# A hybrid attention layer on eight cores: squares of the transposed input for the first norm, four key units ahead of the queries, first transfers in slots of their own

## The chip, the cores and the metric

The kernel runs on all eight cores of one Trainium2 chip, each with the same weights and 64 of the 512 tokens as its own output. The time is device microseconds of the slowest core, the median of several runs. Each core has TensorE (matmul), VectorE, ScalarE, GpSimd and the DMA queue that SyncE feeds; each engine works through its own list in order and waits on semaphores of the others.

## What is computed

The reference, cut to the part around the change (then follow a cross-attention, a gated MLP with a convolution, and a last norm):

```python
a = rmsnorm(x, g_mix)                      # x * rsqrt(mean(x*x) + eps) * g, 512 tokens x 1024
proj = a @ w_in                            # q_f, k_f, v_f, f_logit (8), q_m, k_m, v_m
log_f = log_sigmoid(f_logit + b_forget)    # (8 heads, 512 tokens)
c = cumsum(log_f, axis=-1)
s = q_t . k_s * dh**-0.5 + c[t] - c[s]     # causal; softmax, times v     (8 "FoX" heads)
# the other 8 heads: block-sparse attention with ALiBi; then both through w_out, added to x
```

## The kernel before

Every core computes keys and values of all 512 tokens, but queries, scores and everything behind them only for its own 64 tokens and 2 carried ones. Most matmuls run in a split form: an operand is rounded to its high part by ScalarE, VectorE forms the low part (original minus high), and three products (low by high, high by low, high by high: `mm3`, line 1523) add up in a PSUM bank. All big data come as one stream of entries of 512 KB (128 x 1024 float32) in the order of `RING` (line 106): `xT` (x transposed, four entries of two k tiles), `xs` (x by rows, four entries, only for the sums of squares), `w` (chunks of weights), `ms`, `mT` (the same of the memory). SyncE issues them in that order (line 616) into slots; a slot is free when the entry in it has been cut or used. Eight "raw" slots serve the opening; further ones (kinds T, K, V, S, G, F, M, L, P) open later as other tiles end.

The first group's chunks are ordered by `KQ_ORDER` (line 66): K0, K1, K2, four query chunks (used unsplit, in float32), K3; chunks 8 to 11 are its values. TensorE's order at the start (line 1659): 16 warm-up matmuls on zeros; for each of the eight k tiles two products with the forget gate's weights (`wf`, 8 columns, high and low) and three of K0; then K1, K2, "RX" (the turn of r, line 1687), the four query chunks (line 1684, 1558), K3, V0 (the first value unit), QT (the turn of the scaled queries, line 1644), V1, V2, then S0 (the first score step, line 1584), alternating with further value units.

r is the inverse rms of all tokens. ScalarE squares the `xs` entries with a sum along the row (line 768), VectorE makes r from the five columns (`inv_rms`, line 563) and spreads it over 128 columns (line 1122), TensorE turns it into a row, ScalarE copies it to `r_row` (line 831). Each K unit is scaled by `r_row` on VectorE (line 1141, "K"), rounded by ScalarE (line 855) and its low half made by VectorE (line 1130, "KL").

The steps of ScalarE and VectorE around this are one list written by hand in `first_steps` (line 213), `EW_STEPS`; each of the two engines goes through it and does its part of each step. "W" c is the rounding (ScalarE, line 555) and the cut (VectorE, line 561) of chunk c. The forget gate has four steps: C0 (VectorE, line 1202: gate sums, times r, plus bias), C1 (ScalarE, line 835: Abs, Exp, Ln), C2 (VectorE: subtraction and scan), C3 (ScalarE and VectorE: high and low half of c). "QS" (line 1231) scales the queries into `q_tok`, which QT needs. Before, the list of the first group was: RX, K0, K1, KL0, KL1, W7, K2, W8, KL2, W9, C0, QS, C1, K3, KL3, V0, C2, QT, C3, V1 and so on. V0's first four k tiles need chunk 8 cut, its last four chunk 9 (line 1538); S0 needs QT's halves and c's low half.

GpSimd makes masks and biases once the constants have landed (line 671 to 696).

Of the kernel before, what the change touches and what calls it, by code (L numbers as in the profile page):

```python
# [65 lines left out]
KQ_ORDER = [[("K", 0), ("K", 1), ("K", 2)] + [("Q", j) for j in range(KT // 2)] + [("K", 3)],  # L66
# [26 lines left out]
def ring_order():  # L93
    k3 = kq_chunk("K", 0, 3)
# [39 lines left out]
FIRST_OF = {kind: e for e, (kind, _) in OPENING.items()}  # L134

# [8 lines left out]
def ring_slots():  # L144
# [4 lines left out]
    for r, e in enumerate(RING):  # L149
        for s in range(n, n + OPENING.get(e, ("", 0))[1]):  # L150
            free[s], n = -1, s + 1
        s = min(free, key=lambda s: (free[s], s)) if r >= RPOS[("w", MEMV0)] else r % RAW
# [5 lines left out]
        if SLOT_KIND[s] == "T":  # L158
            del free[s]
# [53 lines left out]
def first_steps():  # L213
# [7 lines left out]
    seen = RPOS[("w", 2)]  # L221
# [37 lines left out]
    def group(g, tail):  # L259
        c0 = W_IN * g  # L260
        S, T, Y = (lambda t: ("S", 5 * g + t)), (lambda t: ("T", 5 * g + t)), (lambda p: ("Y", NPAIR * g + p))
        if g == 0:
            pe.extend([("K", 0, 1), ("K", 0, 2), ("RX",)] + [("Q", 0, j) for j in range(KT // 2)])
            ew.extend([("RX",), ("K", 0, 0), ("K", 0, 1), ("KL", 0, 0), ("KL", 0, 1)])
            cut_chunk(kq_chunk("K", 0, 3))
            ew.append(("K", 0, 2))
            cut_chunk(W_IN - 4)
            ew.append(("KL", 0, 2))
            cut_chunk(W_IN - 3)
            ew.extend([("C0",), ("QS", 0), ("C1",)])  # L270
            unit(("K", 0, 3))
# [57 lines left out]
def hymba_layer(nc, stream, own, own_t, small, const, g_final, out):  # L329
    with ExitStack() as ctx:  # L330
# [45 lines left out]
        with ExitStack() as early:  # L376
            wf = early.enter_context(nc.sbuf_tensor("wf", [P, KT, ZLOW + NH], F32R))
# [239 lines left out]
        def _(sp):  # L617
            sp.dma_start(vec[:, :], small).then_inc(vec_landed, 16)
            for r in range(NRING):
                if BEFORE[r] is not None:  # L620
                    if RING[BEFORE[r]][0] in ("xs", "ms"):
                        sp.wait_ge(squared, SQUARED[BEFORE[r]])
                    elif CUT[BEFORE[r]]:
                        sp.wait_ge(split, SPLITS[BEFORE[r]])
                    else:
# [19 lines left out]
                if RING[r] in HALVED:  # L645
                    for e, n in ((0, 0), (1, 0), (0, 1), (2, 0), (2, 1), (1, 1)) if r == 0 else ():
# [94 lines left out]
        def _(act):  # L741
            act.wait_ge(vec_landed, 16)
            act.wait_ge(zeroed, 1)
            nc.scalar.activation(wf[:, :, 0:NH], vec[:, V_WF:V_WF + KT * NH].rearrange("p (k n) -> p k n", n=NH),
                                 ACT.Copy).then_inc(wf_hi, 1)

            def round_xt(i):
                r = RPOS[("xT", i)]
                for j in range(2):
# [7 lines left out]
                    if k in (0, 3):  # L757
                        round_w0(k // 3)

            def round_w0(n):  # L760
                if n:
                    entry_landed(act, 1)
                else:
                    act.wait_ge(half_landed[1], 16)
                part_ = slice(512 * n, 512 * (n + 1))
                nc.scalar.activation(cut_slot(0)[0][:, part_], entry(1)[:, part_], ACT.Copy).then_inc(rounded, 1)

            def square_rows(name, i):
# [3 lines left out]
                s = S_X if name == "xs" else S_MEM  # L772
                if (name, i) == ("xs", 0):
                    act.wait_ge(cleared, 1)
                nc.scalar.activation(entry(r), entry(r), ACT.Square, accum_out=ss[:, s, i:i + 1]).then_inc(squared, 1)
# [31 lines left out]
            act.wait_ge(own_landed, 16)  # L807
            nc.scalar.activation(junk[0:TOK, :], h[0:TOK, :], ACT.Square, accum_out=ss[0:TOK, S_X, NT:NT + 1])\
# [1197 lines left out]
```

## Time and profile before

| | |
|---|---|
| median of 3 runs (lowest, highest) | 319.89 us (319.27, 320.54) |
| profiled execution, span of the slowest core | 318.8 us |
| spans of the eight cores | 315.1 to 318.8 us |
| TensorE busy | 303.1 us (95%) |
| VectorE, ScalarE, GpSimd busy | 197.2, 168.5, 34.1 us |
| loaded from HBM | 75.72 MB, 238 GB/s over the span |

Times are counted from the first instruction of core 7, the slowest. A timeline row gives start, duration, engine, line, operation, output and inputs with their shape, a count where neighbours are merged, and in brackets the idle time ahead of it and who ended it. Matmuls are pipelined, so the pitch from start to start is what one costs, not its duration. Busy TensorE is no proof of full pace.

### The profile page before, as it was taken

To read this page: it belongs to the slowest core of one execution; us is meant where nothing else is said; L and a number is where in the kernel's file an instruction comes from. 1 tells how busy PE (TensorE), PEld (TensorE's weight loads), DVE (VectorE), ACT (ScalarE), POOL (GpSimd) and SP (SyncE) were. 2 spreads that over 40 slices of the span, in tenths; PEclk is the share of its full clock that TensorE was granted. 3 is DMA by queue.
4 is the path that set the end of the run, shared out by engine and by line. 5 is a ranking of instruction groups with operands and counts; after the bars stand their busy time and mean duration, and the time that the engine had idled before them with its cause. 6 is when DMAs were issued, how large, how long until landed. Compare 5 with 4: busy or idle time off the path is not lost.

```text
span 318.8 us, 5275 instructions; the slowest of 8 cores (315.1 to 318.8 us)
## 1 busy us (share of the span) xinstructions
PE 303.1 (95%) x1995; PEld 228.7 (72%) x1995; DVE 197.2 (62%) x398; ACT 168.5 (53%) x306; POOL 34.1 (11%) x53
## 2 busy tenths in 40 slices
PE   7699999999999999999999999999889999999981
PEld 6377388998877689999996685997446666566640
DVE  2544877845477747456779679876847776652025
ACT  3567356536543325245448664766649868742012
POOL 3003950010010103302300000000000000000000
PEclk9999999999999999999999999999999999999998
DMA  6999993532533290039995998999999999999931
GB/s 125 295 314 334 331 323 122 143 122 68 197 132 132 83 314 3 0 105 273 322 360 204 261 341 276 290 325 311 311 352 319 349 320 324 328 330 340 341 122 34
DMA packets 21574, 76.33 MB, mean 239 GB/s; under 512 B 2411, under 2 KB 2539, under 8 KB 21549
## 3 DMA queue, kind: packets, MB, share of 16 engines
q1 hardware_dynamic: 21469, 75.73, 73.6%
q8 instruction: 16, 0.26, 0.3%
q0 software_dynamic: 80, 0.26, 0.3%
q14 instruction: 9, 0.07, 0.1%
HBM read 75.72 MB, written 0.26 MB: 238 GB/s over the span
## 4 chain that ended last, share of the span: by engine, by line
PE 77%; DMA 12%; DVE 6%; ACT 2%; SPq 1%; issue 1%; ACTq 0%
PE bank L1525 20%; PE bank L1527 19%; PE bank L1526 19%; DMA more<-stream 6%; PE bank L1825 6%; PE bank L1558 5%; DMA h<-own 4%; PE bank L1569 3%; DMA raw<-stream 2%; DVE w_l L561 2%; PE bank L1631 2%; PE bank L1894 1%; PE bank L1599 1%; PE bank L1600 1%; ACT y_f L913 1%
## 5 line engine op out<-in xcount | busy, mean ns | idle before, releaser
L561 DVE TENSOR_TENSOR w_l<-raw,w_h 128x1024 fp32r<-128x1024 f32 x37 | 45.2, 1231 | 12.7 <-ACT w_h L555 12.7
L555 ACT ACTIVATE w_h<-raw 128x1024 fp32r<-128x1024 f32 x37 | 38.4, 1050 | 6.3 <-PE bank L1527 5.4
L1525 PE MATMUL bank<-w_h,a_l 128*66 128x512 f32 x94 | 38.7, 412 | 1.4 <-DVE a_l L1317 1.2
L1527 PE MATMUL bank<-w_h,a_h 128*66 128x512 f32 x94 | 37.0, 393 | 0.0
L1526 PE MATMUL bank<-w_l,a_h 128*66 128x512 f32 x94 | 37.0, 393 | 0.0
L1525 PE MATMUL bank<-w_h,x_l 128*128 128x256 f32 x128 | 36.8, 287 | 0.0
L1527 PE MATMUL bank<-w_h,x_h 128*128 128x256 f32 x128 | 35.9, 281 | 0.0
L1526 PE MATMUL bank<-w_l,x_h 128*128 128x256 f32 x128 | 35.9, 280 | 0.0
L561 DVE TENSOR_TENSOR w_l<-more,w_h 128x1024 fp32r<-128x1024 f32 x24 | 29.0, 1217 | 3.7 <-ACT w_h L555 3.7
L1525 PE MATMUL bank<-x_h,w_l 128*128 128x512 f32 x64 | 25.9, 404 | 0.0
L555 ACT ACTIVATE w_h<-more 128x1024 fp32r<-128x1024 f32 x24 | 24.8, 1051 | 1.9 <-PE bank L1527 1.9
L1527 PE MATMUL bank<-x_h,w_h 128*128 128x512 f32 x64 | 25.3, 395 | 0.0
L1526 PE MATMUL bank<-x_l,w_h 128*128 128x512 f32 x64 | 25.2, 394 | 0.0
L1525 PEld LDWEIGHTS bank<-w_h,x_l 128*128 128x128 f32 x128 | 24.1, 189 | 0.8 <-issue 0.3
L1526 PEld LDWEIGHTS bank<-w_l,x_h 128*128 128x128 f32 x128 | 24.1, 188 | 0.6 <-issue 0.2
L1527 PEld LDWEIGHTS bank<-w_h,x_h 128*128 128x128 f32 x128 | 24.1, 188 | 0.0
L1525 PEld LDWEIGHTS bank<-w_h,a_l 128*66 128x66 f32 x94 | 12.9, 137 | 10.9 <-DVE a_l L1317 2.2
L1527 PEld LDWEIGHTS bank<-w_h,a_h 128*66 128x66 f32 x94 | 12.8, 136 | 8.9
L1526 PEld LDWEIGHTS bank<-w_l,a_h 128*66 128x66 f32 x94 | 12.9, 137 | 8.0 <-issue 0.9
L1525 PE MATMUL bank<-m_h,w_l 128*128 128x256 f32 x64 | 18.4, 288 | 0.0
L1525 PE MATMUL bank<-w_h,m_l 128*128 128x256 f32 x64 | 18.3, 285 | 0.0
L797 ACT ACTIVATE pr<-lg,minima 128x512 f32<-128x512 f32 (+1 forms) x10 | 7.3, 726 | 20.8 <-DVE minima L1167 20.8
(256 smaller groups left out, 656.3 us busy)
## 6 DMA issues: line engine op xcount, KB each, us to landing
raw<-stream SPq DMA_DIRECT2D x57, 512.0 KB, 9.5
more<-stream SPq DMA_DIRECT2D x47, 512.0 KB, 11.8
more_f<-stream SPq DMA_DIRECT2D x12, 512.0 KB, 13.1
more_m<-stream SPq DMA_DIRECT2D x10, 512.0 KB, 16.4
more_t<-stream SPq DMA_DIRECT2D x4, 512.0 KB, 7.8
k_s<-stream SPq DMA_DIRECT2D x4, 512.0 KB, 11.0
raw<-stream SPq DMA_DIRECT2D x6, 256.0 KB, 7.3
lg<-stream SPq DMA_DIRECT2D x3, 512.0 KB, 18.5
```

Of the source, the lines that this page charges most:

```text
L555: nc.scalar.activation(cut_slot(c)[0], entry(r), ACT.Copy).then_inc(rounded, 1)
L561: nc.vector.tensor_tensor(o_l, entry(r), o_h.bitcast(F32), ALU.subtract).then_inc(split, 1)
L797: nc.scalar.activation(pr[0:rows, t % 2, :], lg[0:rows, t % 2, :], ACT.Exp, scale=-1.0, bias=minima[0:rows, t:t + 1], accum_out=sums[0:row ...
L913: ins = nc.scalar.activation(o[:, k, :], b[:, e * TOK:(e + 1) * TOK], ACT.Copy, scale=col(gain + k))
L1525: nc.tensor.matmul(o, sl, mh, start=start, stop=False)
L1526: nc.tensor.matmul(o, sh, ml, start=False, stop=False)
L1527: return nc.tensor.matmul(o, sh, mh, start=False, stop=stop)
L1558: last = nc.tensor.matmul(o, a_f[:, k, :], w[:, j, :], start=k == first, stop=k == end - 1)
L1569: return nc.tensor.transpose(o, src, ident[0:rows, 0:rows])
L1599: nc.tensor.matmul(both, carried_of(qc, j), k_l[:, j, :], start=first, stop=False)
L1631: last = nc.tensor.matmul(YB[hh * HD:(hh + 1) * HD, 0:TOK], v_f[:, k, p * P + hh * HD:p * P + (hh + 1) * HD], pt[:, n % 2, k, hh * TOK:(hh ...
L1825: ins = nc.tensor.matmul(o[a * OWN:(a + 1) * OWN, 0:256], own(k), w[:, j, a * 256:(a + 1) * 256], start=k == first, stop=k == last_k)
```

## The change

- The four `xs` entries are no longer loaded. ScalarE squares the four `xT` entries (`square_x`), VectorE adds them up to one 128 x 512 tile (`add_square`, then a fold of the halves), and TensorE sums that over the partitions with four products of one column, inside K2 after its k tile 3. The turn of r moves into K3, after its k tile 2.
- The first group's chunks are K0 to K3, then the queries. K0 and K1 run interleaved, each product as soon as its halves are there (`first_keys`); K2, K3 and the queries follow. K3 has a bank of its own (`key_bank`).
- The gate's products are done in float32 on the raw `xT` entries, eight instead of sixteen, each k tile of four on its own 32 partitions of the bank (`forget_logits`); their partial sums are copied by ScalarE (three copies instead of one) and added in C0 (five VectorE steps instead of three). `wf` is scaled by the gain on VectorE and no longer split.
- The first six entries lie in slots of their own (kinds M and V), so the eight raw slots hold the next eight. The second weight chunk, too, comes in two halves. The constants are loaded behind chunk 2, the own tokens behind the last `xT`.
- Ten warm-up matmuls instead of sixteen.
- The list of ScalarE and VectorE for the first group is now: RX, K0, K1, KL0, KL1, C0, K2, C1, W8, KL2, K3, W9, C2, KL3, C3, QS, V0, QT, V1 and so on.

The diff, cut to its core:

```diff
-KQ_ORDER = [[("K", 0), ("K", 1), ("K", 2)] + [("Q", j) for j in range(KT // 2)] + [("K", 3)],
+KQ_ORDER = [[("K", p) for p in range(NPAIR)] + [("Q", j) for j in range(KT // 2)],
...
-    order = [("xT", 0), ("w", 0)] + [("xT", i) for i in range(1, 4)] + \
-            [("w", 1), ("xs", 0), ("xs", 1), ("w", 2), ("xs", 2), ("xs", 3), ("w", 3), ("w", 4), ("w", k3)]
-    for c in [c for c in range(5, NW) if c != k3]:
+    order = [("xT", 0), ("w", 0), ("xT", 1), ("w", 1), ("xT", 2), ("xT", 3), ("w", 2), ("w", 3)]
+    for c in range(4, NW):
...
+EARLY = [M0, V0, M0 + 1, V0 + 1, M0 + 2, M0 + 3]
...
-            pe.extend([("K", 0, 1), ("K", 0, 2), ("RX",)] + [("Q", 0, j) for j in range(KT // 2)])
-            ew.extend([("RX",), ("K", 0, 0), ("K", 0, 1), ("KL", 0, 0), ("KL", 0, 1)])
-            cut_chunk(kq_chunk("K", 0, 3))
-            ew.append(("K", 0, 2))
+            pe.extend([("K", 0, 2), ("K", 0, 3)] + [("Q", 0, j) for j in range(KT // 2)])
+            ew.extend([("RX",), ("K", 0, 0), ("K", 0, 1), ("KL", 0, 0), ("KL", 0, 1), ("C0",), ("K", 0, 2), ("C1",)])
             cut_chunk(W_IN - 4)
-            ew.append(("KL", 0, 2))
+            ew.extend([("KL", 0, 2), ("K", 0, 3)])
             cut_chunk(W_IN - 3)
-            ew.extend([("C0",), ("QS", 0), ("C1",)])
-            unit(("K", 0, 3))
+            ew.extend([("C2",), ("KL", 0, 3), ("C3",), ("QS", 0)])
...
         unit(("V", g, 0, 0))
-        if g == 0:
-            ew.append(("C2",))
         unit(("QT", g))
-        if g == 0:
-            ew.append(("C3",))
...
# ScalarE, behind the last xT
-            round_w(act, 1)
-            square_rows("xs", 0)
-            square_rows("xs", 1)
+            square_x(0)
+            square_x(1)
             round_w(act, 2)
-            square_rows("xs", 2)
+            square_x(2)
+            square_x(3)
...
+            round_w(act, 3)
...
+            for q, part_ in enumerate((fz[1], fz[2], s_low[0:NH, :])):
+                nc.scalar.activation(part_, YB[32 * (q + 1):32 * (q + 1) + NH, :], ACT.Copy).then_inc(z_low, 1)
...
# VectorE, behind the last xT
+            add_square(1)
             cut_w(dve, 2)
-            dve.wait_ge(squared, NT)
+            add_square(2)
+            add_square(3)
+            dve.wait_ge(x_added, 3)
+            nc.vector.tensor_tensor(pr[:, 0, :], pr[:, 0, :], pr[:, 1, :], ALU.add).then_inc(x_added, 1)
+            cut_w(dve, 3)
+            dve.wait_ge(x_summed, 1)
...
# TensorE, inside a K unit
+                    if (c, k) == (NPAIR - 2, 3):
+                        pe.wait_ge(x_added, 4)
+                        for i in range(NT):
+                            last = nc.tensor.matmul(PT[1][:, i:i + 1], pr[:, 0, i * P:(i + 1) * P], ones_col,
+                                                    start=True, stop=True)
+                        last.then_inc(x_summed, 1)
+                    if (c, k) == (NPAIR - 1, 2):
+                        turn_r(NT, 1)
...
+            def forget_logits(n):
+                for q in range(4):
+                    k = 4 * n + q
+                    last = nc.tensor.matmul(YB[32 * q:32 * q + NH, :], wf[:, k, :],
+                                            entry(RPOS[("xT", k // 2)])[:, (k % 2) * SEQ:(k % 2 + 1) * SEQ],
+                                            start=n == 0, stop=n == 1)
...
+            for k in range(3):
+                first_keys(0, k)
+            for k in range(3):
+                first_keys(1, k)
+            for k in range(3, KT):
+                first_keys(0, k)
+                if k % 4 == 3:
+                    forget_logits(k // 4)
+                first_keys(1, k)
```

## Rows read from the trace of the kernel before

**Rows 1.** Busy time by stretch: PE, PEld, DVE, ACT, POOL (count), clock, DMA share, GB/s.

```profile
56.00:64.00 8.00, 8.00 (x61) 7.36 (x60) 6.91 (x13) 4.69 (x7) 0.00 (x0) 1.00 0.54 155
...
216.00:224.00 8.00, 8.00 (x51) 6.00 (x51) 4.98 (x6) 5.23 (x9) 0.75 (x1) 1.00 0.96 304
```

**Rows 2.** Timeline of TensorE from K2 to S0.

```profile
25.54 0.39 PE L1525 MATMUL bank<-x_h,w_l 128*128 128x512 f32 x1
...
30.90 0.40 PE L1527 MATMUL bank<-x_h,w_h 128*128 128x512 f32 x1
32.13 0.63 PE L1569 MATMUL bank<-cst,k_s 128*128 128x128 f32 x4 [0.83 <-DVE k_s L1123]
32.71 3.65 PE L1558 MATMUL bank<-raw,xot 128*66 128x512 f32 x8
36.20 3.60 PE L1558 MATMUL bank<-more,xot 128*66 128x512 f32 x8
...
45.23 0.28 PE L1525 MATMUL bank<-w_h,x_l 128*128 128x256 f32 x1
...
48.08 0.41 PE L1569 MATMUL bank<-cst,q_tok 66*128 66x66 f32 x4
...
54.65 0.40 PE L1599 MATMUL bank<-k_l,qc 128*48 128x512 f32 x1 [0.39 <-issue]
```

**Rows 3.** Timeline of VectorE from the inverse rms to the scan.

```profile
28.22 0.17 DVE L577 TENSOR_SCALAR ms<-ss 128x5 f32<-128x5 f32 x1 [4.24 <-ACT raw L775]
...
31.56 0.43 DVE L1123 COPY k_s<-rs 128x512 f32<-128x512 f32 x1
...
33.49 1.29 DVE L1141 TENSOR_TENSOR k_s<-bank,r_row 128x512 f32<-128x512 f32 x2 [0.83 <-ACT r_row L831]
34.88 3.13 DVE L1130 TENSOR_TENSOR k_l<-k_s,k_h 128x512 fp32r<-128x512 f32 x2
...
41.40 1.23 DVE L561 TENSOR_TENSOR w_l<-raw,w_h 128x1024 fp32r<-128x1024 f32 x1 [1.65 <-ACT w_h L555]
42.54 0.68 DVE L1130 TENSOR_TENSOR k_l<-k_s,k_h 128x512 fp32r<-128x512 f32 x1
...
45.40 0.68 DVE L1209 TENSOR_TENSOR pr<-pr,r_row 8x512 f32<-8x512 f32 x1
46.12 0.47 DVE L1211 TENSOR_SCALAR pr<-pr,vec 8x512 f32<-8x512 f32 x1
46.52 0.73 DVE L1237 TENSOR_SCALAR q_tok<-bank,r_q 66x512 f32<-66x512 f32 x1
...
51.71 1.21 DVE L1218 TENSOR_TENSOR_SCAN pr<-y_f,pr 8x512 f32<-8x512 f32 x1
```

**Rows 4.** Timeline of ScalarE: r row, a chunk's rounding, first and last step of C1.

```profile
32.79 0.60 ACT L831 ACTIVATE r_row<-bank 128x512 f32<-128x512 f32 x1 [2.12 <-PE bank L1569]
...
35.35 1.04 ACT L555 ACTIVATE w_h<-raw 128x1024 fp32r<-128x1024 f32 x1
...
46.12 0.72 ACT L839 ACTIVATE lg<-pr,vec 8x512 f32<-8x512 f32 x1 [3.81 <-DVE pr L1209]
...
48.81 0.63 ACT L843 ACTIVATE lg<-lg 8x512 f32<-8x512 f32 x1
```

**Rows 5.** Timeline of ScalarE: rounding of the last two transposed entries.

```profile
13.70 1.34 ACT L755 ACTIVATE x_h<-raw,vec 128x512 fp32r<-128x512 f32 x2 [1.13 <-DMA raw<-stream]
15.43 1.34 ACT L755 ACTIVATE x_h<-raw,vec 128x512 fp32r<-128x512 f32 x2 [0.40 <-DMA raw<-stream]
```

**Rows 6.** Timeline of TensorE: an up projection, two halves of the partitions in turn.

```profile
239.30 1.95 PE L1825 MATMUL bank<-more_f,y_f 128*64 128x256 f32 x16
241.08 1.90 PE L1825 MATMUL bank<-more,y_f 128*64 128x256 f32 x16
```

**Rows 7.** Timeline of GpSimd: first and last step of the masks and biases.

```profile
28.82 0.69 POOL L675 TENSOR_SCALAR dist<-lg,cst 128x512 f32<-128x512 f32 x1 [25.46 <-DMA cst<-consts]
...
40.52 4.05 POOL L692 TENSOR_SCALAR m_bias<-dist,cst 128x512 f32<-128x512 f32 x2
```

More of the change, by code:

```diff
@@ L151, in ring_slots @@
             free[s], n = -1, s + 1
-        s = min(free, key=lambda s: (free[s], s)) if r >= RPOS[("w", MEMV0)] else r % RAW
+        if r < len(EARLY):
+            s = EARLY[r]
+        elif r < RPOS[("w", MEMV0)]:
+            s = (r - len(EARLY)) % RAW
+        else:
+            s = min(free, key=lambda s: (free[s], s))
         before.append(last.get(s))
@@ L664, in _ @@
         def _(pool):
-            for t in (wf, c_hl, q_h, q_l, qc):
+            for t in (c_hl, q_h, q_l, qc):
                 v = t[:, :, :].rearrange("p a b -> p (a b)") if len(t.shape) == 3 else t[:, :]
@@ L756, in round_xt, with round_half, square_x @@
                                          scale=col(V_MIX + k)).then_inc(rounded, 1)
-                    if k in (0, 3):
-                        round_w0(k // 3)
-            def round_w0(n):
+                    for c, n in WITH_X.get(k, ()):
+                        round_half(c, n)
+            def round_half(c, n):
+                r = RPOS[("w", c)]
                 if n:
-                    entry_landed(act, 1)
+                    entry_landed(act, r)
                 else:
-                    act.wait_ge(half_landed[1], 16)
+                    act.wait_ge(half_landed[r], 16)
                 part_ = slice(512 * n, 512 * (n + 1))
-                nc.scalar.activation(cut_slot(0)[0][:, part_], entry(1)[:, part_], ACT.Copy).then_inc(rounded, 1)
+                nc.scalar.activation(cut_slot(c)[0][:, part_], entry(r)[:, part_], ACT.Copy).then_inc(rounded, 1)
+            def square_x(i):
+                if i == 3:
+                    act.wait_ge(x_added, 1)
+                nc.scalar.activation(x_sq[i], entry(RPOS[("xT", i)]), ACT.Square).then_inc(x_squared, 1)
             def square_rows(name, i):
@@ L771, in square_rows @@
                 entry_landed(act, r)
[L772 to L775, printed above, removed]
+                nc.scalar.activation(entry(r), entry(r), ACT.Square, accum_out=ss[:, S_MEM, i:i + 1]).then_inc(squared, 1)
             def round_mt(i):
@@ L1101, in cut_xt, with cut_half_w @@
                         in1=x_h[:, k, :].bitcast(F32), op0=ALU.mult, op1=ALU.subtract).then_inc(split, 1)
-                    if k in (0, 3):
-                        cut_w0(k // 3)
-            def cut_w0(n):
-                dve.wait_ge(rounded, W0_PIECE[n])
+                    for c, n in WITH_X.get(k, ()):
+                        cut_half_w(c, n)
+            def cut_half_w(c, n):
+                dve.wait_ge(rounded, W_PIECE[c][n])
                 part_ = slice(512 * n, 512 * (n + 1))
-                o_h, o_l = cut_slot(0)
-                nc.vector.tensor_tensor(o_l[:, part_], entry(1)[:, part_], o_h[:, part_].bitcast(F32), ALU.subtract)\
+                o_h, o_l = cut_slot(c)
+                nc.vector.tensor_tensor(o_l[:, part_], entry(RPOS[("w", c)])[:, part_], o_h[:, part_].bitcast(F32), ALU.subtract)\
                   .then_inc(split, 1)
@@ L1206, in _ @@
                     nc.vector.tensor_tensor(fz[3], YB[0:NH, :], fz[1], ALU.add).then_inc(f_dve, 1)
-                    dve.wait_ge(f_dve, 1)
+                    for n, part_ in enumerate((fz[2], s_low[0:NH, :])):
+                        dve.wait_ge(z_low, n + 2)
+                        dve.wait_ge(f_dve, n + 1)
+                        nc.vector.tensor_tensor(fz[3], fz[3], part_, ALU.add).then_inc(f_dve, 1)
+                    dve.wait_ge(f_dve, 3)
                     dve.wait_ge(r_row_ready, 1)
                     nc.vector.tensor_tensor(fz[3], fz[3], r_row[0:NH, 0:SEQ], ALU.mult).then_inc(f_dve, 1)
-                    dve.wait_ge(f_dve, 2)
+                    dve.wait_ge(f_dve, 4)
                     nc.vector.tensor_scalar(fz[2], fz[3], vec[0:NH, V_B:V_B + 1], 0.0, ALU.add, ALU.min)\
@@ L1656, in unit, with first_keys @@
                     last.then_inc(pj_done, 1)
[L1659 to L1660 removed]
+            pe.wait_ge(zeroed, 1)
+            for _ in range(10):
                 nc.tensor.matmul(PJ[1][:, :], c_hl[:, 0:P], c_hl[:, :], start=True, stop=True)
[L1662 to L1664 removed]
+            def forget_logits(n):
+                pe.wait_ge(wf_gained, 1)
+                for q in range(4):
[3 more added lines that the diff above has]
+                                            start=n == 0, stop=n == 1)
+                last.then_inc(z_done, 1)
+            def first_keys(c, k):
+                wh, wl = w_view(c, "F")
+                o, half = PJ[c][:, :], k // (KT // 2)
+                pe.wait_ge(rounded, max(X_PIECE[k], W_PIECE[c][half]))
+                nc.tensor.matmul(o, wh[:, k, :], x_h[:, k, :], start=k == 0, stop=False)
                 pe.wait_ge(split, X_PIECE[k])
[L1666 to L1667 removed]
+                nc.tensor.matmul(o, wh[:, k, :], x_l[:, k, :], start=False, stop=False)
+                pe.wait_ge(split, W_PIECE[c][half])
+                last = nc.tensor.matmul(o, wl[:, k, :], x_h[:, k, :], start=False, stop=k == KT - 1)
                 if k == KT - 1:
[L1669 to L1673 removed]
+                    last.then_inc(used, 1)
+            for k in range(3):
[7 more added lines that the diff above has]
+                first_keys(1, k)
             for s in PE_STEPS:
```

112 lines of the change are left out of this document (58 added, 54 removed).

## The prediction, made before the changed kernel ran

> **What bounds the kernel now.** I read four views. First the busy time by stretch [rows 1]: from 56 to 224 us TensorE is busy 8.00 us of every 8 (21 slices, the first and the last are shown) at a granted clock of 1.00, the 2.4 GHz level. Whatever is late at 56 us stays late, since nothing behind it has slack to absorb it, and a start that is early is kept for the same reason: the transfers of the later stages are released by TensorE's and VectorE's own progress. So the change, which touches only the first 55 us, is worth what it moves the start of the first score step (S0, line 1599). Second, TensorE in order of time [rows 2]: the third key unit starts at 25.54, the turn of r (the inverse rms as a row) waits 0.83 us for VectorE and starts at 32.13, the query products take 32.71 to about 39.8, the fourth key unit follows, the first value unit V0 starts at 45.23, the turn of the queries (QT) at 48.08, S0 at 54.65 after 0.39 us of waiting for the low half of c. Third and fourth, VectorE [rows 3] and ScalarE [rows 4] from 28 to 54 us: both work through one handwritten list, in order. The reader is to see that before the change everything that V0 and QT need is made while TensorE is busy with the queries and K3: the cut of weight chunk 8 (row at 41.40) ends at 42.6, 2.6 us ahead of V0; the scaled queries (row at 46.52) are there at 47.25, 0.8 ahead of QT; and the log-sigmoid chain (C1 on ScalarE, 46.12 to 49.4) runs behind both cuts.
>
> I call E the end of the turn of r; before, E is 32.13 + 0.63 = 32.76, QT starts at E + 15.3 and S0 at E + 21.9.
>
> **Up to E.** Four row entries of 512 KB are no longer loaded, and their squares by rows go. The last transposed entry is now behind one more weight entry: today the rounding of xT3 starts at 15.43 as it lands [rows 5]; an estimate of 1.7 us for 512 KB (13.70 to 15.43, the two entries' rounding starts) puts it at 17.1, its two roundings (1.34) and cut (0.75) at 19.2. TensorE interleaves K0 and K1 instead of K0 with the gate products. The fourth of the eight half entries that now come first lands four halves of 0.85 us ahead of 13.70, at 10.3; rounded and cut (1.4) the third k tile is whole at 11.7, and from its end at 12.4 on TensorE has work all the time: 39 of the 48 matmuls of K0 and K1 at the pitch of 0.233 us of K2 (24 from 25.54 to 31.13 [rows 2]), 9.1 us. The sixteen gate products of before (3.7 us) become eight in full float32. Such a product of 512 columns costs 0.88 us (16 records of the query products in 7.04 us, two to a product [rows 2]), so 7.0 us if they run one by one. They write four disjoint sets of partitions. The nearest row is the up projection, two disjoint halves of 256 columns: 16 records in 1.78 us, 0.111 each, where the query rate gives 0.22 [rows 6]: halves run side by side. Two at once would be 3.5 us, four at once 1.8. I take 1.8, because disjoint halves overlap fully, and keep 3.5 as the other end. K1 then ends at 12.4 + 9.1 + 1.8 = 23.3 (25.0), against 25.54.
> The Trainium skill, TensorEngine Tiling (Array Packing), section Theoretical Speedup, allows a factor of up to 4 for outputs of at most 32 columns; no run here shows more than two. By it the figure is 1.8, by the row alone 3.5.
>
> From there TensorE does K2 (5.6), four one-column products (0.5, priced as the four transposes of the turn, 0.63 with its start), three k steps of K3 (2.1) and the turn (0.6): E = 32.1, with TensorE at the turn at 31.5. The other arm is VectorE's: x rounded at 18.5, two squares of 128x1024, priced as the rounding of a chunk, 1.05 [rows 4], to 20.6, W2 rounded to 21.6; add 21.8, cut W2 23.0, adds 24.2 and 25.4, fold 26.1 (1.2 each, as the cut at 41.40 [rows 3]), sums 26.6, cut W3 to 27.3, copy 0.2, inverse rms 3.34 and spread 0.44 (28.22 to 32.0 [rows 3]) = 31.3, just ahead of TensorE. The arms nearly tie, so a delay of either shows in E. The constants land before W3 now, so GpSimd's mask work, 28.82 to 44.57 [rows 7], moves to about 20 to 36 and lies beside these adds. Its price: two key cuts of 0.68 took 3.13 beside it (+1.8), the weight cut at 41.40 took 1.23 beside it, as elsewhere (0). I take +0.6 with ends of 0 and 2: E = 32.8, that is, the same as before.
> By the Trainium skill, SBUF — State Buffer, section Who interferes with whom, a VectorE operation with two SBUF inputs against a GpSimd one that reads SBUF blocks until the first has finished; the key cuts agree, the weight cut doesn't. Applied to every add and cut it gives the upper end.
>
> Ten warm-up products for sixteen cost nothing: these lie ahead of the first data.
>
> **From E to V0, QT and S0: the part that decides.** TensorE needs only the rest of K3 (15 x 0.233 = 3.5) and the queries (7.1): it stands at V0 at E + 10.6, where before it came at E + 12.5. But the list of VectorE and ScalarE was reordered: C0 now lies before K2, C1 before chunk 8, C2, K3's low half and C3 before the scaling of the queries (QS). Walk it, with durations of [rows 3, 4]:
> r row to SBUF 0.73; K0 and K1 scaled 1.29: E + 2.0. Their low halves, the second waiting for ScalarE's k_h: E + 3.4 (5.25 if GpSimd stretches them as before). C0 has five dependent steps instead of three: four at a pitch of 0.71, one of 0.40: E + 6.65. K2 scaled 0.65: E + 7.3. ScalarE, in order: K2's high half 0.6, then C1's Abs, Exp, table load and Ln, 3.25 (46.12 to 49.35): E + 11.15, and only then chunk 8 rounded, 1.05; VectorE cuts it, 1.2: E + 13.45. V0 can't start sooner: a stall of 2.9 us.
> Behind that cut on VectorE: K2's low half 0.63, K3 scaled 0.65 (E + 14.7); ScalarE K3's high half 0.6 and only then chunk 9, 1.05; cut 1.2: E + 17.6. V0's first half took 1.42 from 13.45, so its second half waits 2.7 us and V0 ends at E + 19.0.
> Then C2 (0.67 and the scan 1.15: E + 19.4), K3's low half 0.65, C3 0.7 (its ScalarE half lies beside K3's low half), QS 0.73: E + 21.5. QT waits 2.5 us more. So QT is at E + 21.5 instead of E + 15.3; the price of the order is 6.2 us. Behind QT come V1, V2 and S0 as before without the wait of 0.39 for c: S0 at QT + 6.2.
>
> **Sum.** S0 = 32.8 + 21.5 + 6.2 = 60.5 against 54.65: +5.85. The profiled span of 318.8 becomes 324.65; the median shown, 319.89, stands 1.09 above that span, so the time is 325.7.
> What is late next after these stalls: nothing, TensorE runs on at its own pace as from 56 us on today. The 2 MB of loads that go are hidden: the waits that end ahead of the turn of r and of S0 are for VectorE and the sequencer [rows 2], none for a transfer.
>
> **Rivals.** (a) Faster: the list isn't what ends last. If chunk 8, chunk 9 and the queries are ready when TensorE comes, as they are today, the shorter way counts: V0 at E + 10.6, QT at E + 13.5, S0 at E + 19.7 = 52.5, 2.15 us earlier: 317.7. For it speaks the margin of today, 2.6 us ahead of V0 and 0.8 ahead of QT. Against it: ScalarE's queue is in order and C1 alone holds it 3.25 us, and C1 hangs on C0, which hangs on the r row. It decides only if the walk above is over 8 us too long. 8%. (b) About the same: only one of the three stalls is left, for instance QT's, because the C steps take less than today's rows; the price is then 2 to 3 us less the 2.2 of (a): 319.5 to 321.5. 8%. (c) E is late: the gate products go two at once (+1.7) or GpSimd blocks the adds and the key cuts (+2 and +1.8): 327.5 to 330. 14%. (d) The clock falls in the new gaps of 2.5 to 2.9 us, and V1 and V2 (5.9 us) run at 1.2 GHz: +3 to 6, 328.5 to 331.5. Against it: the granted clock is 1.00 in the stretches shown [rows 1]. For it: no row has gaps of that length with so little between them. The Trainium skill, TensorE: Matmul & The Clock Gate, section Part 1, says that the default state is throttled and activity releases it; no row here shows it fall. 6%.
>
> **How the numbers follow.** The forecast (323.9 to 327.5) has 64%. Range 321.0 to 330.0: it takes in (c) and half of (b), leaves out (a) and half of (d), with the far ends of the rest some 16%. Faster 0.09, same 0.07, slower 0.84, where 0.5% (1.6 us) is about what a measurement of this kernel can tell from no change.
>
> **What would show it.** In the profile of the changed kernel: TensorE idle ahead of V0, in its middle and ahead of QT, released by VectorE's cut of chunk 8, its cut of chunk 9 and the scaling of the queries; ScalarE's Ln ahead of the rounding of chunk 8; E near 32.8; S0 near 60.5; from there on the same distances as today. It is wrong if V0 starts before 44, or if QT follows V0 without a wait.

## The result and the profile after

| | before | after |
|---|---|---|
| median of the runs (lowest) | 320.22 us (319.27) | 331.25 us (330.17) |
| profiled execution, slowest core | 318.8 us, core 7 | 329.5 us, core 5 |
| mean span of the eight cores | 317.2 us | 327.1 us |

The ratio is 1.034 [1.0309, 1.0372]: slower, as forecast, but 1.25 us above the upper end of the range and 5.5 us above the forecast. One of the four runs of each kernel (329.06 and 339.91 us) was some 9 us longer than its others, and the ratio leaves these two out.

First the list of spans and granted clocks by core of the changed kernel, two of the eight.

```profile
core 5: 329.5 us, clock 0.971
...
core 7: 323.5 us, clock 0.990
```

Core 7, the slowest before, is now the fastest; the cores don't change alike. Next the busy time by stretch of core 5 (columns as in [rows 1]).

```profile
8.00:16.00 8.00, 7.88 (x29) 4.96 (x29) 6.13 (x9) 5.54 (x9) 0.00 (x0) 0.79 1.02 313
...
40.00:48.00 8.00, 4.98 (x12) 1.38 (x10) 3.07 (x5) 4.73 (x6) 0.00 (x0) 0.96 0.71 211
48.00:56.00 8.00, 5.83 (x24) 5.27 (x24) 6.17 (x9) 2.21 (x3) 0.00 (x0) 0.50 0.56 183
56.00:64.00 8.00, 7.68 (x49) 7.71 (x50) 3.82 (x9) 2.90 (x6) 0.00 (x0) 0.69 0.01 3
```

Two things stand here. TensorE has holes from 40 to 56 us, where it has none from 56 on in [rows 1]. And with them the granted clock falls to 0.50 (the 1.2 GHz level throughout) and is 0.69 behind them. Which waits these are is in TensorE's waits (total us, count, longest) of core 5:

```profile
PE bank L1558 <- DVE w_l L567: 4.4, 2, 3.3
...
PE bank L1612 <- DVE k_s L1136: 1.4, 1, 1.4
...
PE bank L1612 <- DVE q_tok L1270: 1.2, 1, 1.2
```

They are the three that the prediction named (the first row holds two), and that of the turn of r besides. The other cores have the same ones; the second and third come to as much as 2.34 and 2.39 us there. TensorE in order of time, core 5, against [rows 2]:

```profile
15.27 1.04 PE L1716 MATMUL bank<-more_m,r_row 128*8 128x512 f32 x8
16.25 0.50 PE L1726 MATMUL bank<-x_h,w_h 128*128 128x512 f32 x1
...
26.62 0.95 PE L1572 MATMUL bank<-y_f,pr 128*128 128x1 f32 x8
27.43 0.48 PE L1558 MATMUL bank<-x_h,w_l 128*128 128x512 f32 x1
...
33.99 0.63 PE L1612 MATMUL bank<-cst,k_s 128*128 128x128 f32 x4 [1.42 <-DVE k_s L1136]
...
48.26 0.55 PE L1558 MATMUL bank<-w_h,x_l 128*128 128x256 f32 x1 [3.28 <-DVE w_l L567]
...
52.24 0.58 PE L1558 MATMUL bank<-w_h,x_l 128*128 128x256 f32 x1 [1.08 <-DVE w_l L567]
...
56.32 0.67 PE L1612 MATMUL bank<-cst,q_tok 66*128 66x66 f32 x4 [1.15 <-DVE q_tok L1270]
...
64.37 0.39 PE L1642 MATMUL bank<-k_l,qc 128*48 128x512 f32 x1
```

The turn starts at 33.99 instead of 32.13, V0 at 48.26 instead of 45.23, QT at 56.32 instead of 48.08, S0 at 64.37 instead of 54.65. ScalarE of the same core, against [rows 4, 5]:

```profile
5.14 1.28 ACT L761 ACT_TABLE_LOAD   x1 [5.14 <-DMA more_m<-stream]
...
42.59 0.71 ACT L852 ACTIVATE lg<-pr,vec 8x512 f32<-8x512 f32 x1
...
45.27 0.63 ACT L856 ACTIVATE lg<-lg 8x512 f32<-8x512 f32 x1
45.81 1.04 ACT L561 ACTIVATE w_h<-more 128x1024 fp32r<-128x1024 f32 x1
...
49.88 1.04 ACT L561 ACTIVATE w_h<-more 128x1024 fp32r<-128x1024 f32 x1
```

The rounding of chunk 8 (45.81) starts as C1's last step ends, as the walk had it; V0 waits for that chunk's cut. VectorE of the same core, against [rows 3]:

```profile
27.80 0.17 DVE L583 TENSOR_SCALAR ms<-ss 128x5 f32<-128x5 f32 x1
...
28.77 1.15 DVE L603 TENSOR_TENSOR rm<-rm,mh 128x5 f32<-128x5 f32 x1
29.95 1.22 DVE L610 SCALAR_TENSOR_TENSOR rs<-rm,rs 128x5 f32<-128x5 f32 x1
...
32.88 0.97 DVE L1136 COPY k_s<-rs 128x512 f32<-128x512 f32 x1
...
46.88 1.23 DVE L567 TENSOR_TENSOR w_l<-more,w_h 128x1024 fp32r<-128x1024 f32 x1 [4.86 <-ACT w_h L561]
...
50.96 1.22 DVE L567 TENSOR_TENSOR w_l<-more,w_h 128x1024 fp32r<-128x1024 f32 x1 [1.65 <-ACT w_h L561]
...
55.43 0.75 DVE L1270 TENSOR_SCALAR q_tok<-bank,r_q 66x512 f32<-66x512 f32 x1
```

The two cuts and the scaling end right where V0, its second half and QT start. Further up, steps of 128x5 that take 0.17 us where nothing disturbs them take 1.15 and 1.22: the inverse rms needs 5.08 us (27.80 to 32.88) against 3.34 in [rows 3]. GpSimd's queue, same core, shows what lies beside it; it was 28.82 to 44.57 in [rows 7]:

```profile
19.42 2.41 POOL L684 TENSOR_SCALAR dist<-lg,cst 128x512 f32<-128x512 f32 x1 [16.36 <-DMA cst<-consts]
...
28.58 1.30 POOL L691 TENSOR_TENSOR dist<-dist,f_mask 128x512 f32<-128x512 f32 x1
29.86 1.28 POOL L692 TENSOR_TENSOR mc_bias<-mc_bias,fc_mask 16x512 f32<-16x512 f32 x1
...
32.82 3.13 POOL L701 TENSOR_SCALAR m_bias<-dist,cst 128x512 f32<-128x512 f32 x2
```

The two long steps of VectorE (28.77 to 29.92, 29.95 to 31.17) lie beside GpSimd's two two-input steps (28.58 to 29.88, 29.86 to 31.14) and end with them. Before, these two steps came later, the first at 34.52 on core 7, and lay beside the two key cuts that took 3.13 us [rows 3]:

```profile
34.52 1.27 POOL L682 TENSOR_TENSOR dist<-dist,f_mask 128x512 f32<-128x512 f32 x1
```

Since the cores differ, I compare means over the eight cores, each read from TensorE's timeline in one execution (us; e1 to e12 are the experiments below; turn, QT and S0 are starts; the last column is the ratio to the kernel before).

| kernel | turn | turn to QT | QT to S0 | S0 | S0 to the end | ratio |
|---|---|---|---|---|---|---|
| before | 30.61 | 16.12 | 6.37 | 53.09 | 264.11 | |
| after | 33.93 | 22.32 | 7.35 | 63.59 | 263.51 | 1.034 |
| e1 | 34.28 | 13.81 | 6.26 | 54.35 | 264.30 | 1.003 |
| e2 | 34.32 | 20.37 | 6.68 | 61.37 | 263.77 | 1.0244 |
| e3 | 35.05 | 22.33 | 6.00 | 63.37 | 264.28 | 1.0281 |
| e4 | 33.02 | 24.21 | 7.26 | 64.49 | 263.80 | 1.0337 |
| e5 | 32.73 | 13.65 | 7.36 | 53.74 | 263.73 | 1.001 |
| e6 | 33.97 | 13.67 | 5.94 | 53.58 | 262.58 | 1.0012 |
| e7 | 32.02 | 13.65 | 7.35 | 53.01 | 262.88 | 0.9999 |
| e8 | 30.41 | 23.78 | 6.79 | 60.98 | 263.02 | 1.0262 |
| e9 | 32.48 | 13.64 | 5.96 | 52.08 | 263.68 | 0.9969 |
| e10 | 32.34 | 13.65 | 5.98 | 51.96 | 264.25 | 0.995 |
| e11 | 35.10 | 22.32 | 7.44 | 64.87 | 264.87 | 1.0344 |
| e12 | 32.38 | 13.65 | 5.96 | 51.98 | 262.58 | 1.0003 |

S0 is 10.5 us later: the turn gives 3.3, the way from the turn to QT 6.2, from QT to S0 1.0. Behind S0 nothing changed (264.1 and 263.5).

### The profile page after: what moved, and what is told of

It reads as the page before. It is cut to its first block, busy times and chain, and to the rows that moved or that the text cites. A ratio compares the mean times of both kernels' runs of the same rounds, so it can differ in the third digit from the quotient of the medians.

```text
span 329.5 us, 5292 instructions; the slowest of 8 cores (323.5 to 329.5 us)
## 1 busy us (share of the span) xinstructions
PE 307.8 (93%) x1997; PEld 231.9 (70%) x1997; DVE 204.4 (62%) x407; ACT 169.3 (51%) x304; POOL 34.6 (10%) x52
## 4 chain that ended last, share of the span: by engine, by line
PE 76%; DVE 8%; DMA 7%; ACT 4%; issue 2%; SPq 0%; DVEq 0%; ACTq 0%
PE bank L1558 19%; PE bank L1559 18%; PE bank L1560 18%; PE bank L1891 6%; DMA raw<-stream 6%; PE bank L1612 3%; PE bank L1601 3%; DVE w_l L567 2%; DMA more_m<-stream 2%; PE bank L1674 1%; PE bank L1728 1%; PE bank L1726 1%; PE bank L1730 1%; PE bank L1960 1%; ACT w_h L561 1%
## 5 line engine op out<-in xcount | busy, mean ns | idle before, releaser
L1558 PE MATMUL bank<-w_h,x_l 128*128 128x256 f32 x128 | 39.0, 305 | 4.4 <-DVE w_l L567 4.4
L567 DVE TENSOR_TENSOR w_l<-more,w_h 128x1024 fp32r<-128x1024 f32 x27 | 32.7, 1220 | 15.1 <-ACT w_h L561 15.0
L567 DVE TENSOR_TENSOR w_l<-raw,w_h 128x1024 fp32r<-128x1024 f32 x33 | 39.8, 1219 | 2.3 <-ACT w_h L561 2.3
L561 ACT ACTIVATE w_h<-raw 128x1024 fp32r<-128x1024 f32 x33 | 34.1, 1050 | 1.5 <-PE bank L1560 1.4
L561 ACT ACTIVATE w_h<-more 128x1024 fp32r<-128x1024 f32 x27 | 28.1, 1052 | 5.8 <-PE bank L1560 5.8
L1558 PEld LDWEIGHTS bank<-w_h,x_l 128*128 128x128 f32 x128 | 26.2, 204 | 6.3 <-issue 4.4
L1558 PE MATMUL bank<-x_h,w_l 128*128 128x512 f32 x48 | 19.5, 406 | 0.0
L1559 PE MATMUL bank<-x_l,w_h 128*128 128x512 f32 x48 | 18.9, 394 | 0.0
L1560 PE MATMUL bank<-x_h,w_h 128*128 128x512 f32 x48 | 18.9, 393 | 0.0
L1560 PE MATMUL bank<-m_h,w_h 128*128 128x256 f32 x64 | 18.0, 282 | 0.0
```

What stands on the lines that cost most here:

```text
L561: nc.scalar.activation(cut_slot(c)[0], entry(r), ACT.Copy).then_inc(rounded, 1)
L567: nc.vector.tensor_tensor(o_l, entry(r), o_h.bitcast(F32), ALU.subtract).then_inc(split, 1)
L1558: nc.tensor.matmul(o, sl, mh, start=start, stop=False)
L1559: nc.tensor.matmul(o, sh, ml, start=False, stop=False)
L1560: return nc.tensor.matmul(o, sh, mh, start=False, stop=stop)
```

## The experiments

Unless said otherwise the edits are to the changed kernel.

**e1: the list put back in the order of need.** Chunk 8 goes ahead of C0, chunk 9 ahead of C1, QS ahead of K3, C2 behind V0, C3 behind QT.

```diff
-("KL", 0, 1), ("C0",), ("K", 0, 2), ("C1",)])
+("KL", 0, 1)])
 cut_chunk(W_IN - 4)
-ew.extend([("KL", 0, 2), ("K", 0, 3)])
+ew.append(("C0",))
 cut_chunk(W_IN - 3)
-ew.extend([("C2",), ("KL", 0, 3), ("C3",), ("QS", 0)])
+ew.extend([("C1",), ("K", 0, 2), ("KL", 0, 2), ("QS", 0), ("K", 0, 3), ("KL", 0, 3)])
...
 unit(("V", g, 0, 0))
+if g == 0:
+    ew.append(("C2",))
 unit(("QT", g))
+if g == 0:
+    ew.append(("C3",))
```

> The changed kernel with its list of ScalarE and VectorE put back in the manner of before: chunk 8 ahead of C0, chunk 9 ahead of C1, the scaling of the queries ahead of K3's scaling, C2 behind V0, C3 behind QT. Theory (the order of the list makes the three stalls, the gaps let the clock fall): V0 starts at E + 10.7 with no wait, QT at E + 13.6, the granted clock stays at 1.00 from 40 to 64 us, S0 at E + 19.8 to 20.3; with E at 34.6 as in the changed kernel that is about 54.7 and a time of 319 to 321. Rival A (the clock alone, the stalls would be taken back elsewhere): with no gaps the time falls by the 2 us of slow V units only, to about 329. Rival B (the new slots, the missing entries or the interleaved keys cost it): the time stays near 331.

322.97 us, ratio 1.003 [1.0002, 1.0059]. TensorE's timeline of core 3:

```profile
35.95 0.63 PE L1616 MATMUL bank<-cst,k_s 128*128 128x128 f32 x4 [0.64 <-DVE k_s L1140]
...
46.38 0.68 PE L1562 MATMUL bank<-w_h,x_l 128*128 128x256 f32 x1
...
49.76 0.43 PE L1616 MATMUL bank<-cst,q_tok 66*128 66x66 f32 x4
...
56.00 0.40 PE L1646 MATMUL bank<-k_l,qc 128*48 128x512 f32 x1
```

No bracket stands behind V0, QT or S0: all three waits are gone, the clock is 1.00 from 40 to 64 us, and turn to QT falls from 22.32 to 13.81, below the 16.12 of before. S0 is 9.2 us earlier, so the order of the list is nearly the whole loss. The other parts together leave 1.3 us at S0: the turn is 3.7 later than before, the way from the turn to QT 2.3 shorter.

**e2: QS alone ahead of C2.**

```diff
-            ew.extend([("C2",), ("KL", 0, 3), ("C3",), ("QS", 0)])
+            ew.extend([("QS", 0), ("C2",), ("KL", 0, 3), ("C3",)])
```

> One step moved: the scaling of the queries ahead of C2. Theory: the third stall goes (QT follows V0 without a wait, near E + 19.5 instead of E + 21.7), the first two stay; the gap that is left is shorter, but the clock has fallen already in the first two, so V1 and V2 still run partly at 1.2 GHz: 2 to 2.5 us less, 328.5 to 329.5. Rival A (clock alone): no change, 331. Rival B: no change, 331.

329.13 us, 1.0244 [1.017, 1.0318]. Turn to QT 20.37, 1.95 less: the third wait is QS's place behind C2, KL3 and C3. The other two waits stay.

**e3: the gaps filled, to hold the clock.** TensorE multiplies tiles that are there already, into a free bank that nobody reads, 12 products ahead of V0, 10 between its halves, 10 ahead of QT.

```diff
+            def fill(n):
+                for _ in range(n):
+                    nc.tensor.matmul(PT[1][:, :], x_h[:, 0, 0:P], x_h[:, 1, :], start=True, stop=True)
...
```

> The list as in the changed kernel; TensorE runs products that nobody reads (12 ahead of V0, 10 between its halves, 10 ahead of QT, 512 columns each) where it would wait. Theory: the stalls stay in length, QT still at about E + 21.7, but the granted clock stays at 1.00 from 40 to 64 us, V1 and V2 run at a pitch of 0.118 instead of 0.213 for a part, S0 at QT + 6.2 instead of up to QT + 8.05: 1.5 to 2 us less, about 329.5. Rival A (the clock is the whole cost): most of the 11 us comes back, 321 to 323. Rival B: no change or slower by the products.

331.13 us, 1.0281 [1.023, 1.0332]. Busy time by stretch of core 4:

```profile
48.00:56.00 8.00, 7.41 (x43) 6.02 (x42) 6.20 (x8) 2.21 (x3) 0.00 (x0) 1.00 0.67 196
56.00:64.00 8.00, 7.91 (x60) 7.05 (x59) 5.66 (x11) 2.89 (x6) 0.00 (x0) 1.00 0.08 17
```

The clock stays at 1.00 on all cores and QT to S0 is 6.00 instead of 7.35, so the low clock costs 1.35 us there on the mean. Turn to QT stays at 22.33: ahead of QT the slow products lie beneath the waits and cost nothing. The time hardly gains, since the turn came 1.1 us later in this execution, ahead of the first added product. So a mean turn moves by about as much from one execution to the next: the changed kernel, e1, e2 and e3, whose code up to the turn is the same, have 33.93 to 35.05.

**e4: the masks late.** GpSimd's mask work waits until r has been spread.

```diff
+            pool.wait_ge(r_spread_ready, 1)
```

> GpSimd's masks wait until r is spread. Theory (GpSimd beside VectorE stretches the inverse rms from 3.3 to 5.0 us and the adds by 1 us): E comes 1.5 to 2.5 us earlier, at about 32.5, the turn of r hardly waits; GpSimd then stretches the key cuts behind E instead, up to 1.9 us, since the list from E to QT is the bound: 0 to 2 us less, about 330. Rival (the adds and sums are late for another reason): E stays at 34.6.

332.84 us, 1.0337 [1.0286, 1.0389]. The wait ahead of the turn is gone, and the mean turn 0.9 us earlier; but turn to QT grows by 1.9. VectorE's timeline of core 0:

```profile
31.95 0.17 DVE L610 SCALAR_TENSOR_TENSOR rs<-rm,rs 128x5 f32<-128x5 f32 x1
...
33.35 0.43 DVE L1137 COPY k_s<-rs 128x512 f32<-128x512 f32 x1
...
40.40 1.21 DVE L1240 TENSOR_TENSOR pr<-pr 8x512 f32<-8x512 f32 x1
41.72 1.56 DVE L1240 TENSOR_TENSOR pr<-pr,s_low 8x512 f32<-8x512 f32 x1
43.32 1.06 DVE L1243 TENSOR_TENSOR pr<-pr,r_row 8x512 f32<-8x512 f32 x1
```

The inverse rms is at its undisturbed price (all steps 0.17, 2.28 us in sum), and C0's steps, beside the masks now, cost 1.06 to 1.56 where [rows 3] has 0.68. The price of the masks moves with them, and is paid where what they disturb ends last.

**e5: list and masks together.** e1's list with QS ahead of KL2, and e4's wait.

> The list put back as in the run with the cuts first (and the scaling of the queries ahead of K2's low half), and GpSimd's masks wait until r is spread. Theory (the turn waits 0.6 to 1.0 us on VectorE because GpSimd stretches the adds and the inverse rms; behind E the list now has over a us of room): no wait ahead of the turn, QT still at about E + 13.2, S0 0.6 to 1 us earlier, 322 or a little less where the cuts-first run had 323. Rival (the room behind E doesn't do): the stretched key cuts delay V0 or QT by 1 to 2 us, 323 to 325.

320.5 us, 1.001 [0.9991, 1.003]. The turn is at 32.73, 1.55 ahead of e1's, and turn to QT is 13.65 (13.81 in e1): with the cuts early in the list, late masks disturb nothing that ends last before QT. But QT to S0 is 7.36: now V1 waits for the scaling of K3.

**e6, e7: sixteen warm-up products again**, on e5's list with the masks early (e6) and late (e7).

```diff
-            for _ in range(10):
+            for _ in range(16):
```

> The list put back, and sixteen warm-up products as in the kernel before instead of ten. Theory (with ten the clock is at 1.2 GHz again when K0 begins, some twelve products cost 0.43 instead of 0.233 us): the granted clock is 1.00 from 8 to 16 us instead of 0.6 to 0.8, the turn and S0 come 1 to 2.5 us earlier, 320.5 to 322. Rival (the data are late anyway, the slow products hide behind the transfers; VectorE holds the turn): the clock is 1.00 but the turn stays where it is and only waits longer, 323.

> List put back, late masks and sixteen warm-up products. Theory (both arms ahead of E freed): the turn at about 31.5 to 32 without a wait, S0 near 52.5, 320 to 321, one to two us under the kernel before at best. Rival (one arm alone holds E): as the better one of the two single runs.

e6: 320.56 us, 1.0012 [0.9987, 1.0038]; e7: 319.93 us, 0.9999 [0.9965, 1.0032]. The stretch of e6 that had a clock of 0.79 above (core 7):

```profile
8.00:16.00 8.00, 7.57 (x32) 4.12 (x31) 4.74 (x8) 4.62 (x8) 0.00 (x0) 1.00 1.02 294
```

The clock is full there and on six other cores (0.79 on core 2), but e6's turn stays at 33.97 and waits 0.70 for VectorE: with the masks early, VectorE ends last there. With them late (e7) the turn comes 0.7 us ahead of e5's, but e9 below, whose code up to the turn is e7's, has 32.48, only 0.25 ahead: what the six products are worth isn't told apart from the scatter. Both timings agree with no difference from e5. VectorE of e7, core 1, and below it TensorE of the same core (its first product with x, the turn, V1):

```profile
34.74 2.21 DVE L571 TENSOR_TENSOR w_l<-more,w_h 128x1024 fp32r<-128x1024 f32 x1 [0.25 <-ACT w_h L565]
```

```profile
7.75 0.50 PE L1731 MATMUL bank<-x_h,w_h 128*128 128x512 f32 x1 [0.55 <-ACT w_h L778]
...
30.47 0.60 PE L1617 MATMUL bank<-cst,k_s 128*128 128x128 f32 x4
...
45.69 0.39 PE L1563 MATMUL bank<-w_h,x_l 128*128 128x256 f32 x1 [1.17 <-DVE k_s L1159]
```

The inverse rms is 2.28 us again (25.86 to 28.14); a chunk's cut beside the masks took 2.21 here, not 1.2. The last line is V1: it waits 1.17 us for K3's scaling (L1159), the last wait of this stretch.

**e8: the new list alone, in the kernel before.** Everything else as before.

```diff
-            ew.append(("K", 0, 2))
+            ew.extend([("C0",), ("K", 0, 2), ("C1",)])
             cut_chunk(W_IN - 4)
-            ew.append(("KL", 0, 2))
+            pe.append(("K", 0, 3))
+            ew.extend([("KL", 0, 2), ("K", 0, 3)])
             cut_chunk(W_IN - 3)
-            ew.extend([("C0",), ("QS", 0), ("C1",)])
-            unit(("K", 0, 3))
+            ew.extend([("C2",), ("KL", 0, 3), ("C3",), ("QS", 0)])
...
```

> The kernel before with nothing but the new list: C0 ahead of K2's scaling, C1 ahead of chunk 8, then K2's low half, K3, chunk 9, C2, K3's low half, C3, the scaling of the queries. Theory (the order alone makes the stalls): E as before (32.8 on the slowest core), a short wait ahead of V0, 1 to 2 us in its middle and 2 us ahead of QT, QT at about E + 20.4 instead of E + 15.3; 4 to 6 us slower, 325 to 327. Rival (it needs the interleaved keys and the new slots too): within 1 us of the kernel before.

328.5 us, 1.0262 [1.0225, 1.0299]. TensorE's waits of core 6:

```profile
PE bank L1521 <- DVE w_l L557: 4.7, 2, 2.4
...
PE bank L1565 <- DVE q_tok L1233: 2.0, 1, 2.0
```

The same three waits, 6.7 us together, out of the list alone: S0 7.9 us later with the turn where it was (30.41). That is more than expected, as the masks lie beside the list in this kernel: turn to QT is 23.78, near e4's 24.21.

**e9: K3's scaling ahead of K2's low half**, in e7.

```diff
-("QS", 0), ("KL", 0, 2), ("K", 0, 3), ("KL", 0, 3)])
+("QS", 0), ("K", 0, 3), ("KL", 0, 2), ("KL", 0, 3)])
```

> As the run with list, late masks and sixteen warm-ups, and K3's scaling one step earlier, ahead of K2's low half: V1 waited 1.17 us for it there (its bank is counted as K3's). Theory (TensorE is the bound from E to S0, this is its last wait): S0 at QT + 6.0 instead of + 7.35 on every core, 1.2 us less: 318.7. Rival (the next thing in the list is late, K2's low half or c): S0 stays at QT + 7, 320.

320.6 us against 321.63 on the same chip, 0.9969 [0.9947, 0.9991]. QT to S0 is 5.96: V1's wait is gone. S0 is 0.9 earlier than in e7, though the turn lay 0.5 later; the time expected was 318.7.

**e10, e11: ScalarE's function table loaded early**, by an activation of one element on zeros, in e9 (e10) and in the changed kernel (e11).

```diff
+            act.wait_ge(zeroed, 1)
+            nc.scalar.activation(junk[0:1, 0:1], c_hl[0:1, 0:1].bitcast(F32), ACT.Copy)
```

> As the run before it in this set, and ScalarE does one product of one element as its first work, so that its function table is loaded (1.28 us) ahead of the data and not behind the first entry. Theory (the first rounding, and with it all of K0 and K1, starts 1.3 us late in the changed kernel): the first rounding starts as its entry lands, 1 to 1.3 us earlier; the turn and S0 follow by 0.5 to 1.3 us where TensorE is the bound: 317.5 to 318.5. Rival (the later transfers are the bound of K0 and K1): first rounding earlier, the turn the same, no change.

> The changed kernel with that one product of ScalarE and nothing else. Theory (E is set by two arms that nearly tie; the table is 1.3 us of both): the turn comes 0.5 to 1.3 us earlier on the mean of the cores than in the changed kernel (33.9), the time about 330. Rival: the turn stays at 33.9, 331.

e10: 320.15 us against 321.63, 0.995 [0.9929, 0.9971]; e11: 332.77 us, 1.0344 [1.0284, 1.0404]. ScalarE of e10, core 2:

```profile
0.73 1.28 ACT L757 ACT_TABLE_LOAD   x1 [0.73 <-PEq L2073]
...
4.52 0.72 ACT L768 ACTIVATE x_h<-more_m,vec 128x512 fp32r<-128x512 f32 x1 [2.29 <-DMA more_m<-stream]
...
9.52 0.72 ACT L768 ACTIVATE x_h<-more_m,vec 128x512 fp32r<-128x512 f32 x1 [3.75 <-DMA more_m<-stream]
```

The load is out of the way and the first rounding starts as the data land (mean 4.75 instead of 6.10 in e9). The turn hardly moves (32.34, 32.48), and in e11 it isn't earlier either (35.10): the next rounding waits for its transfer, 3.75 us on this core of e10, and on the mean starts at 8.26 where e9 has 8.27. The expected 317.5 to 318.5 isn't reached. e10 has the lowest ratio of these kernels, 0.5% below the kernel before; its interval overlaps e9's.

**e12: a transfer held back.** In e10, SyncE issues chunk 2 only when most of x has been rounded.

```diff
+                if RING[r] == ("w", 2):
+                    sp.wait_ge(rounded, X_PIECE[5])
```

> As the run with the table loaded early, and SyncE issues chunk 2 and what follows only when the second last transposed entry has been rounded (near 15.5 us), as the fuller slots of the kernel before held them back until 13.3. Theory (the opening is bound by the transposed entries, and transfers issued behind them take bandwidth from the last one): the last rounding starts 0.3 to 0.8 us earlier, the turn and S0 by as much: 0.5 us less. Rival (the transfers land in order, one more entry ahead is the whole delay): last rounding and turn the same, or later where chunk 2 or the constants now come late.

319.91 us, 1.0003 [0.9965, 1.0041]. No difference from the kernel before is shown. The rounding of the last entry of x starts 0.6 us earlier on the mean (16.41 for 17.00), the turn doesn't (32.38). So neither the table load nor the last entry of x bounds the turn of e10. Its trace shows what does: from 12 us to the turn TensorE waits 0.4 us in all on one core and next to nothing on the other seven (0.02 at most), so the turn is the end of TensorE's own work. Three cores (1, 2 and 6) have a granted clock of 0.79 from 8 to 16 us, behind waits of 0.8 to 2.6 us for the rounding of x, and the latest turns, 33.57 to 34.15; the others have 31.05 to 32.10.

## Why the prediction was wrong in size, point by point

- **What bounds the kernel: right.** S0 to the end is 262.6 to 264.9 us in every kernel of the table; what the change did, it did ahead of S0.
- **The price of the list, E to QT: right.** The forecast was E + 21.5 instead of E + 15.3, +6.2; the means give 22.32 and 16.12 from the turn's start, +6.2, and e1, e2 and e8 show that it is the list's order. On core 5, where E is 34.62, the cuts and QS end at E + 13.5, E + 17.6 and E + 21.6; the walk had 13.45, 17.6 and 21.5. The stalls that it put at 2.9, 2.7 and 2.5 us are 3.28, 1.08 and 1.15. The second and the third are smaller since V0's own products filled that time: at the low clock its first half took 2.9 us (48.26 to 51.16) where the walk had 1.42. That costs nothing, as e3, at the full clock, shows with the same turn to QT.
- **"I take +0.6 with ends of 0 and 2: E = 32.8, that is, the same as before": this step failed.** (Its own terms, 31.5, 0.6 for the turn and 0.6, add up to 32.7.) By itself it was not far off for core 7, whose turn went from 32.13 to 32.86 (32.2 forecast), and whose S0 came at 61.19 (60.5 forecast). But core 7 had the latest turn of all eight before. The others' stood at 29.07 to 31.47, as on core 0, a row of ScalarE's timeline and two of TensorE's (its first product with x, the turn):

```profile
12.93 1.34 ACT L755 ACTIVATE x_h<-raw,vec 128x512 fp32r<-128x512 f32 x2 [0.34 <-DMA raw<-stream]
```

```profile
7.79 0.40 PE L1666 MATMUL bank<-x_l,wf 128*40 128x512 f32 x1
...
29.07 0.63 PE L1569 MATMUL bank<-cst,k_s 128*128 128x128 f32 x4
```

  There the last entry of x is rounded at 12.93, not at 15.43 [rows 5]. Those cores lost up to 4.2 us (29.07 to 33.30 on core 0), and one of them became the slowest. Two things were mis-sized. The first is TensorE's own work ahead of the turn, which grew. From its first product with x to the turn core 0 needed 21.28 us, 0.3 of them waits; core 1 of e7, with no wait and at the full clock, needs 22.72, that is 1.7 us more of work, where the prediction's own prices (2.1 of K3, 0.5 of sums, 1.8 of gate products instead of 3.7) make 0.7. Core 7 hid part of it: its first product came 0.5 us earlier, and its waits up to the turn, the longest of all cores before, fell from 3.5 to 2.4 us. The second is GpSimd's term: +0.6 with ends of 0 and 2. On core 5 VectorE reached the inverse rms at 27.80, near the 27.5 of the walk; then it took 5.08 and the copy 0.97 where the sum had 3.34 and 0.44, 2.3 us more; the sum priced GpSimd on the adds and cuts, and its two two-input steps fell on the inverse rms. Late masks bring the mean turn forward by 0.9 (e4), 1.55 (e5 against e1) and 1.95 (e7 against e6).
- **"Ten warm-up products for sixteen cost nothing": missed for the clock, not settled for the time.** On six cores the clock was 0.57 to 0.80 from 8 to 16 us; with sixteen it was 1.00 on seven of the eight (e6). A clock of 0.79 over 8 us takes 1.7 us of TensorE's pace (an estimate from that figure). Yet the mean turn is only 0.7 us earlier in e7 than in e5, which is within the scatter, and no earlier in e6, where VectorE ends last.
- **The clock behind the stalls, rival (d) at 6%: it happened.** QT to S0 is 7.35 instead of 6.37 on the mean, 6.0 on two cores and 7.5 to 8.05 on the others; on core 5 it is 8.05, where the slowest core before had 6.57. The forecast of QT + 6.2 held for those two cores alone. The rival's +3 to 6 was too much, since V1 and V2 are only partly at the low level, and V0's share is hidden. My only evidence against it, 1.00 in stretches without gaps, said nothing of stretches with gaps.
- **Gate products: the value taken was right.** Four take 0.98 us (15.27 to 16.25; two records to a product), against 0.88 forecast for four at once. The Trainium skill, TensorEngine Tiling (Array Packing), section Theoretical Speedup, has the factor of up to 4 for at most 32 columns; the trace agrees, with 0.98 us for four where one alone is 0.88. The one-column products took 0.81 (26.62 to 27.43) against 0.5.
- **The sum.** Core 5 after against core 7 before, the slowest each: turn +1.86, turn to QT +6.38, QT to S0 +1.48, S0 to the end +0.98, together 10.7, where the forecast had 0, 6.2, -0.4 and 0. The 0.98 comes of comparing two different cores (the means have -0.6), and the median stands 1.75 above the profiled span, not 1.09. Rivals (c) and (d) both came, each in part, on top of the forecast; the range left no room for the two together. (c) came with a late E, but not by the parts it named: on core 5 the gate products went four at once, the last add ended at 25.55, 1.1 us ahead of the sums, and the two key cuts took 1.29 us.

## What to carry to other kernels

A list that several engines walk in order should be sorted by when the consumer comes, and a long dependent chain with a late consumer (here the gate's) goes behind the short steps that the next matmuls wait for: that alone was worth 9.2 of the 10.5 us at S0 (e1). When a start hangs on transfers, read it on all cores before pricing it, as the slowest core's row hides how early the others are and which will be slowest next. Where a forecast opens stalls on TensorE, count the lower clock behind them in the sum. Where a GpSimd stage moves, look up which steps of VectorE it will lie beside, the small dependent ones above all.

## What was not expected of the hardware

- Steps of 128x5 on VectorE beside GpSimd's mask work take up to 1.22 us instead of 0.17, so a chain of small steps suffers more than the big cuts: 5.08 against 2.28 us. The Trainium skill, SBUF — State Buffer, section Who interferes with whom, lets two-input operations of VectorE block against a GpSimd one that reads SBUF; the rows at 28.77 and 29.95 agree, each ending within 0.05 us of GpSimd's two-input step. The same section counts copies among the operations that can contend: the copy of r took 0.97 on core 5, 0.43 on cores 3 and 7.
- The clock fell to 0.50 with no wait of TensorE longer than 3.3 us, and in e8 on all eight cores with none ahead of it longer than 2.6. In the changed kernel six of the eight cores paid for it behind QT, while two ran from QT to S0 in 6.0 us, the time of the full clock.
- Loading ScalarE's table ahead of the data brings the first rounding forward by 1.35 us and the turn by next to nothing (32.34 for 32.48).
